# Paired PSUM banks, side items emptied by ScalarE and GpSimd, and an earlier weight load in a hybrid decoder step

**Profile.** The page is one execution under the profiler, slowest core; times in us unless marked ns, Lnnn a source line. Parts: engine busy times, 40 slices in busy tenths (PEclk is TensorE's granted clock), DMA queues, the critical chain, the costliest instruction groups (busy, mean ns, idle before and its releaser), DMA issues.

```text
span 697.5 us, 18358 instructions; the slowest of 8 cores (671.0 to 697.5 us)
## 1 busy us (share of the span) xinstructions
PE 609.8 (87%) x7726; PEld 561.7 (81%) x7726; DVE 415.1 (60%) x966; ACT 248.2 (36%) x537; POOL 277.0 (40%) x377
## 2 busy tenths in 40 slices
PE   2799998999999965779999989899999799898794
PEld 2789997998898955768888878788888688787693
DVE  3938897558695002755676745757678946523323
ACT  5813131122222114453454428163636037212202
POOL 6712599989850002564333333315252713000000
PEclk9999999699999996998999979999999979778698
DMA  8823333144423259656222104040403020303332
GB/s 261 171 76 129 115 62 81 26 86 83 94 58 68 48 167 283 152 177 107 66 94 91 69 1 158 2 156 3 157 2 127 15 109 3 123 1 122 122 103 96
DMA packets 60722, 67.33 MB, mean 97 GB/s; under 512 B 30856, under 2 KB 45064, under 8 KB 60640
## 3 DMA queue, kind: packets, MB, share of 16 engines
q1 hardware_dynamic: 55968, 65.85, 33.4%
q10 hardware_dynamic: 4672, 0.31, 0.5%
HBM read 56.61 MB, written 8.13 MB: 93 GB/s over the span
## 4 chain that ended last, share of the span: by engine, by line
PE 40%; DVE 11%; ACT 6%; DMA 3%; issue 2%; POOL 0%; DVEq 0%; SPq 0%; ACTq 0%
PE bank L1986 14%; PE bank L1980 10%; PE bank L1976 3%; PE bank L2076 3%; PE bank L2209 2%; DMA own_w_even<-in_w_in 2%; PE bank L2052 2%; PE bank L2162 1%; PE bank L2146 1%; DVE pm L1698 1%; PE bank L1994 1%; PE bank L2068 1%; DMA raw<-projected 1%; ACT L1539 1%; PE bank L2155 1%
## 5 line engine op out<-in xcount | busy, mean ns | idle before, releaser
L341 PE MATMUL proj_ps<-h_hi,w_high 128*128 128x384 f32 (+1 forms) x312 | 106.6, 342 | 0.8 <-PEq L195 0.8
L343 PE MATMUL proj_ps<-h_hi,w_low 128*128 128x384 f32 (+1 forms) x312 | 102.9, 330 | 0.0
L342 PE MATMUL proj_ps<-h_lo,w_high 128*128 128x384 f32 (+1 forms) x312 | 102.9, 330 | 0.0
L1427 POOL TENSOR_TENSOR ab_levels<-ab_t,level_masks 128x512 f32<-128x512 f32 x33 | 48.1, 1485 | 64.7 <-DVE ab_t L1778 64.7
L1980 PE MATMUL bank<-h_ext,own_w_odd 128*128 128x136 f32 (+1 forms) x384 | 60.8, 305 | 2.4 <-DVE gated L1678 2.4
L341 PEld LDWEIGHTS proj_ps<-h_hi,w_high 128*128 128x128 f32 x312 | 61.3, 196 | 1.2 <-ACT proj_out L223 1.1
L342 PEld LDWEIGHTS proj_ps<-h_lo,w_high 128*128 128x128 f32 x312 | 61.5, 197 | 0.0
L1815 DVE TENSOR_TENSOR t_t<-t_t,bank 128x256 f32<-128x256 f32 (+1 forms) x84 | 33.6, 407 | 46.7 <-PE bank L1986 46.2
L343 PEld LDWEIGHTS proj_ps<-h_hi,w_low 128*128 128x128 f32 x312 | 61.3, 197 | 0.0
L1986 PE MATMUL bank<-t_t,x_m 64*64 64x64 f32 x1312 | 56.3, 229 | 2.8 <-ACT x_m L1471 2.4
L1986 PE MATMUL bank<-t_m,ab_levels 64*64 64x64 f32 x1312 | 56.6, 230 | 1.6 <-DVE ak_t L1799 1.1
(11 more groups left out here) (344 smaller groups left out, 1334.7 us busy)
## 6 DMA issues: line engine op xcount, KB each, us to landing
own_w_odd<-in_w_in SPq DMA_DIRECT2D x5, 2048.0 KB, 10.0
own_w_even<-in_w_in SPq DMA_DIRECT2D x4, 2048.0 KB, 10.6
w_raw<-in_w_in SPq DMA_DIRECT2D x13, 512.0 KB, 4.8
own_w_even<-in_w_up SPq DMA_DIRECT2D x3, 2048.0 KB, 11.0
projected<-proj_out SPq DMA_DIRECT2D x9, 516.5 KB, 5.6
raw<-projected SPq DMA_DIRECT2D x8, 580.5 KB, 5.4
xt<-in_x_window SPq DMA_DIRECT2D x8, 512.0 KB, 9.0
s_u_chunks<-proj_out SPq DMA_DIRECT2D x4, 516.0 KB, 3.3
```

The lines of the kernel that those rows point to most:

```text
L341: pe.matmul(out, whi, xhi, start=first, stop=False)
L342: pe.matmul(out, whi, xlo, start=False, stop=False)
L343: return pe.matmul(out, wlo, xhi, start=False, stop=last)
L1427: tt(abm[n], ab, e.lv[:, n:n + 1, :].to_broadcast((P, H, C)), ALU.mult).then_inc(ev["abm"], 1)
```

**Old kernel.**

| | before |
|---|---|
| median of 3 runs | 700.59 us (698.55 to 703.13) |
| profiled execution | 699.25 us, slowest core's span 697.5 us |
| cores, span | 671.0 to 697.5 us |
| TensorE matmul, busy | 609.8 us (87%) |
| VectorE, ScalarE, GpSimd busy | 415.1, 248.2, 277.0 us |
| mean granted TensorE clock of the slowest core | 0.925 |

**Reference program.**

```python
h = rmsnorm(x, g_pre)
s5_x, s5_z, rw_p, rw_z, pl_x, pl_z, gate_cols = split(h @ w_in)
y_s5 = s5_mix(s5_x, ...)        # diagonal complex SSM, gelu, sigmoid GLU
y_rw = rwkv_mix(rw_p, ...)      # 8 heads, state s (64 x 64) each, step by step:
#   sa = s @ -kk;  s = s * w + sa (kk*a) + v k;  o = s @ r; then a group norm
y_pl = pool_mix(pl_x, ...)      # (trailing means of 2, 4, 8, 16 rows - x) @ pool_w * pool_scale
u_s5 = (y_s5 * silu(s5_z)) @ w_up_s5     # likewise u_rw, u_pl
gates = sigmoid(gate_cols)
merged = gates[0] * u_s5 + gates[1] * u_rw + gates[2] * u_pl
y = x + rmsnorm(merged @ w_o, g_post)
```

**Change tried.**

- The eight PSUM banks become four PSUM tensors of two banks each. The masks of a product, and the w sum, run over both banks in one instruction.
- The T·w products put odd heads into the other chunk's rows of their bank; ScalarE reads them there.
- Items up0, up2 and pool are copied by ScalarE into one of three side buffers; GpSimd does their arithmetic, as "side" steps in the list.
- The four weight blocks of the pool input are loaded near the end of the first stage, each after the "r" block whose room it takes. 40 parts are dealt ahead of everything in the second stage; both opening slots still end at 50 and 100 parts.
- The first gate group goes ahead of glu; tanh and key after the last mix step; pool sums in four steps; the load of the next raw tile at the last mix step.

```diff
@@ first stage, sync
                 next_block(len(blocks) - 1)
+                for m in range(WB):
+                    sp.wait_ge(r_mm, m + 1)
+                    sp.dma_start(e.own_w0[:, :].rearrange("p (m f) -> p m f", m=WB)[:, m], io["w_in"][B_PLX + m].rearrange("p k n -> p (k n)")).then_inc(e.pool_w_loaded[m], 16)
...
-GROUPS = [("in", B_RW), ("in", B_PLX), ("in", B_S5Z), ("glu", 0), ("in", B_GATE), ("in", B_GATE + 4), ("up", 0),
+GROUPS = [("in", B_RW), ("in", B_PLX), ("in", B_S5Z), ("in", B_GATE), ("glu", 0), ("in", B_GATE + 4), ("up", 0),
...
-    ("s", 0), ("mu", 0), ("X", 0, 0), ("mu", 1), ("X", 0, 1), ("XT", 0, 0), ("XT", 0, 1), ("o",), ("tanh",),
-    ("key",), ("turn", 2), ("X", 1, 0), ("X", 1, 1), ("mu", 2), ("y",), ("sq",), ("XT", 1, 0), ("lora",),
+    ("s", 0), ("mu", 0), ("X", 0, 0), ("mu", 1), ("X", 0, 1), ("XT", 0, 0), ("XT", 0, 1), ("o",),
+    ("turn", 2), ("X", 1, 0), ("X", 1, 1), ("mu", 2), ("tanh",), ("key",), ("y",), ("sq",), ("XT", 1, 0), ("lora",),
...
-START_SHARE = 50
-FIRST_SHARE = 0
+OPENING = {'lora': 7, 'ssq': 7, 'rn': 1}
+START_SHARES = {-2: 50, -1: 50}
+FIRST_SHARE = 40
...
+SIDE_KINDS = ("up0", "up2", "pool")
+SUMS_AT = [FIRST_OF[2] + n for n in (2, 3, 4, 6)]
@@ schedule
+            if part == parts_of(n) - 1:
+                if ITEMS[n][0] in SIDE_KINDS:
+                    waiting.append(n)
+                    if len(waiting) > 2:
+                        plan.append(("side", waiting.pop(0)))
+                if n in SUMS_AT:
+                    plan.append(("pool_sums", SUMS_AT.index(n)))
...
+                if s[0] in ("shift", "key", "feat", "ba"):
+                    plan.extend(("side", waiting.pop(0)) for _ in range(len(waiting)))
@@ gpsimd
+                def own(n):
+                    kind, g, m, at = ITEMS[n]
+                    u = side_out[sides.index(n) % 3]
+                    evacuated(pool, n)
...
+                    evacuated(pool, gate_items[kind, at])
+                    if kind == "up0":
+                        tt(acc[:, at, :], u, gate[:, at, :], ALU.mult).then_inc(ev["side_used"], 1)
+                    else:
+                        ch.after(tt(u, u, gate[:, at, :], ALU.mult))
+                        ch.wait()
+                        side_used(pool, ITEM_AT["up0", at])
+                        tt(acc[:, at, :], acc[:, at, :], u, ALU.add).then_inc(ev["side_used"], 1)
@@ scalar
+                    if n in sides:
+                        s = sides.index(n)
+                        if s >= 3:
+                            act.wait_ge(ev["side_used"], s - 2)
+                        copy(side_out[s % 3], region(n)).then_inc(done, 1)
+                        return
...
-                        one = copy(half(nzs[i % 2][rows], par), q4(CC[par], 1)[rows], scale=-1.0)
+                        one = copy(half(nzs[i % 2][rows], par), q4(CC[par], 1)[rows_of(side(c, par))], scale=-1.0)
@@ vector
-                    for par in (0, 1):
-                        ch.after(tt(half(tmp, par), q4(PP[par]), mask(e.pair_st), ALU.mult))
-                    for par in (0, 1):
-                        one = tt(half(ab, par), q4(PP[par], 0), mask(e.up_strict), ALU.mult)
-                    one.then_inc(ev["ab"], 1)
+                    ch.after(tt(both(tmp), q8(PP2), mask2(e.pair_st), ALU.mult))
+                    tt(both(ab), q8(PP2), mask2(e.up_strict), ALU.mult).then_inc(ev["ab"], 1)
...
-                    for par in (0, 1):
-                        tt(half(w_[rows], par), q4(CC[par])[rows], half(yks[i % 2][rows], par), ALU.add).then_inc(ev["w_sb"], 1)
+                    tt(both(w_[rows]), q8(CC2[rows]), both(yks[i % 2][rows]), ALU.add).then_inc(ev["w_sb"], 2)
@@ tensor, T·w products (side(c, par) is c for even heads, 1 - c for odd)
-                    for h in (*range(0, H, 2), *range(1, H, 2)):
+                    for h in range(H):
                         par = h % 2
-                        mm = quad(CC[par], c, c, 4 * HD + (h // 2) * HD, tts[i % 2], w_, h, **one)
+                        mm = quad(CC[par], c, side(c, par), 4 * HD + (h // 2) * HD, tts[i % 2], w_, h, **one)
```

More of the change, by code:

```diff
@@ L1112, in schedule @@
     parts = [(n, part) for n in range(len(ITEMS) - N_TAIL) for part in range(parts_of(n))]
-    plan, done, first = [], 0, 0
+    plan, done, first, waiting = [], 0, 0, []
     def deal(until):
@@ L1129, in schedule @@
         if i < 0:
-            share = START_SHARE
+            share = START_SHARES[i]
         elif i >= N - 1:
@@ L1133, in schedule @@
         else:
-            share = (len(parts) - 2 * START_SHARE - CLUMP * (N - 1) - SAMPLE_SHARE - LAST_SHARE) * count(steps) / rest
-        total, so_far = max(count(steps), 1), 0
+            share = (len(parts) - sum(START_SHARES.values()) - CLUMP * (N - 1) - SAMPLE_SHARE - LAST_SHARE) * count(steps) / rest
+        weights = OPENING if i == -2 else PRODUCTS
+        total, so_far = max(sum(weights.get(s[0], 0) for s in steps), 1), 0
         for s in steps:
@@ L1148, in schedule @@
     deal(len(parts))
+    plan.extend(("side", n) for n in waiting)
     return plan
@@ L1208, in phase_mix @@
         pooled, inv, pw = (sb(n, [P, WB, k])[:, :, :] for n, k in (("pooled", OWN), ("pool_inv", OWN), ("pool_w", P)))
+        side_out = [sb(f"side{n}", [P, OWN])[:, :] for n in range(3)]
         y_t = gate
@@ L1215, in phase_mix @@
         o_ss, o_s1, o_root, o_rstd = (sb(n, [P, k]) for n, k in (("o_ss", 4), ("o_s1", 2), ("o_root", 2), ("o_rstd", 2)))
-        bank = [ctx.enter_context(nc.psum_tensor(f"bank{i}", [P, 512], F32)) for i in range(8)]
-        FB, AA, PP, CC = bank[0:2], bank[2:4], bank[4:6], bank[6:8]
+        pairs = [ctx.enter_context(nc.psum_tensor(f"banks{i}", [P, 1024], F32)) for i in range(4)]
+        FB, AA, PP, CC = ([x[:, 0:512], x[:, 512:1024]] for x in pairs)
+        AA2, PP2, CC2 = (x[:, :] for x in pairs[1:])
         P0, P1, C0, C1 = *PP, *CC
@@ L1239, in q4, with q8, both @@
             return bk[:, 4 * C * z:4 * C * (z + 1)].rearrange("p (h t) -> p h t", h=4)
+        def q8(x, z=0):
+            return x.rearrange("p (o z h t) -> p o z h t", o=2, z=2, h=4)[:, :, z]
+        def both(x):
+            return x.rearrange("p (b o) t -> p o b t", o=2)
         def half(x, par):
@@ L1246, in rows_of, with side @@
             return slice(C * c, C * c + C)
+        def side(c, par):
+            return c if par == 0 else 1 - c
         def rows_in(j):
@@ L1266, in evacuated, with side_used @@
             eng.wait_ge(own_free[n % REGIONS], n // REGIONS + 1)
+        sides = [n for n, x in enumerate(ITEMS) if x[0] in ("up0", "up2", "pool")]
+        gate_items = {(f"up{(GROUPS[g][1] - B_GATE) // KT}", at): n for n, (kind, g, m, at) in enumerate(ITEMS) if kind == "gate"}
+        def side_used(eng, n):
+            eng.wait_ge(ev["side_used"], sides.index(n) + 1)
         def begin_state(i, c):
@@ L1324, in _ @@
                 load_raw(0)
-                load_group(1)
+                load_group(2)
                 sp.dma_start(us[:, :, 0:BUF], io["state_pool"]).then_inc(ev["small_loaded"], 16)
@@ L1337, in _ @@
                 for step in PLAN:
-                    if step[0] == "shift" and 2 <= step[1] + 1 < N:
+                    if step[0] == "mu" and step[2] == 2 and 2 <= step[1] + 1 < N:
                         load_raw(step[1] + 1)
@@ L1342, in _ @@
                         group += 1
-                    if step[0] == "pool_sums":
+                    if step == ("pool_sums", WB - 1):
                         sp.wait_ge(ev["pool_sums"], 1)
@@ L1427, in levels, with pool_sums @@
                         tt(abm[n], ab, e.lv[:, n:n + 1, :].to_broadcast((P, H, C)), ALU.mult).then_inc(ev["abm"], 1)
[L1429 to L1436, removed]
+                def pool_sums(g):
+                    if g == 0:
+                        pool.wait_ge(ev["small_loaded"], 16 * 3)
+                        for b in range(WB):
+                            evacuated(pool, ITEM_AT["pool_in", b])
+                        ch.after(pool.tensor_copy(us[:, :, BUF:BUF + NS], ux[:, :, EXT - NS:EXT]))
+                        ch.wait()
+                    for g in (g,):
                         src, ssrc = ux[:, g, BEFORE - BUF:BEFORE + OWN_P], us[:, g]
@@ L1451, in pool_sums @@
                         ch.wait()
-                    pool.sem_inc(ev["pool_sums"], 1)
+                    if g == WB - 1:
+                        pool.sem_inc(ev["pool_sums"], 1)
+                def own(n):
+                    kind, g, m, at = ITEMS[n]
+                    u = side_out[sides.index(n) % 3]
+                    evacuated(pool, n)
+                    if kind == "pool":
+                        scale = VAT["pool_scale"][0] + at
+                        evacuated(pool, n - 4)
+                        ch.after(tt(u, u, v[:, scale:scale + 1].to_broadcast((P, OWN)), ALU.mult))
+                        ch.wait()
```

(47 more changed lines are left out.)

19 lines of the change are left out of this document (8 added, 11 removed).

**After the run.** New time over old: 0.966, so faster.

The changed kernel takes 675.6 us (median of 4, 674.2 to 677.6) against 700.4 us (median of 4) before; the ratio is 0.966 (0.962 to 0.970). On a second chip it takes 681.6 us against 705.7, ratio 0.976 (0.970 to 0.982).

What follows compares the result with a forecast made beforehand. TensorE was taken to set the second stage's pace. From 700.6 us, 8.5 (T·w products), 2 (opening) and 3.5 (shorter chains) were subtracted, about 686.5; predicted 686 us, 673 to 697 in 8 of 10 cases.

Steps and rivals of the forecast that it cites:

- what TensorE saves itself: Second stage, T·w products: 272 instructions at 79 ns would cost 47 ns like the state products, counting in full, 8.5 us.
- Twenty items fewer on VectorE: Second stage: fewer VectorE items shorten chains whose TensorE waits are each a few us; part of 3.5 us.
- a sum of shorter chains: Second stage: two-bank masks and w sum, fewer VectorE items, later tanh, pool sums in four pieces; 3.5 us from TensorE's idle time.
- the strongest way to the other side: Tiles: GpSimd releases side buffers late, TensorE stalls 0.8 us at 20 items, opening gains nil; 704 us, no separate chance given.
- what the other engines save there counts only where TensorE waited for them: Second stage, 340 to 520 us: TensorE sets the pace, so other engines' savings count only at its waits; no own size.
- The opening: Second stage's start: 40 parts could fill the 13.96 us tanh wait, but the chain from lora runs exposed; 2 us, not 14.
- The wait of 14 us for tanh: Opening, first tile: 40 parts could run during this 13.96 us wait, but only 2 us would be gained.
- the shortened chain: Opening, lora to first pairwise product: exposed with ten parts left, shorter without pool input items on ScalarE; within the 2 us.
- The Silu table ahead of tanh: Opening, ScalarE: z's Silu table comes ahead of tanh, counted against the shortened chain; no own size.
- Masks and w sum over two banks: Second stage, VectorE: mask products and w sum in one instruction each shorten chains TensorE waits for; part of 3.5 us.

**Why the prediction was right on the time and wrong on most of its terms.**

The forecast of 686 us (673 to 697) came true as "faster" and in its range, but it was 10 us above the 675.6 us measured on the first chip. Of its terms, what TensorE saves itself was counted too high (8.5 us, some 3 stayed), three others too low (2, 3.5 and nothing, where about 5, 8 and 6 us came). That the errors partly cancel is luck, and so is a part of how near the sum came.

**The largest single part of the outcome is that ScalarE and GpSimd empty twenty items, two of the three kinds of up items and the pool items, in place of VectorE.** Put alone into the kernel before, this made it faster by 1.1% (ratio 0.989, 0.985 to 0.993), 7.6 us of 700; taken out of the changed kernel, it cost about 8 us by the ratios (0.988 against 0.976), with intervals that overlap. In the kernel before, VectorE reached the up items only behind the masks and the first inverse step of the next tile. Both PSUM regions were full and TensorE stood for 3.0 us on every core; on five of eight it ran at a granted clock of 0.50, its level of 1.2 GHz, for 3 to 14 us around and behind that wait. A second such wait, of 2.4 us, was followed by 10.2 us at 0.50 on all eight. Of the 8.4 us that the tiles gained from this part alone on the mean of cores (6.2 on cores 0 to 3), 2.9 were idle time and 5.5 were clock.

The forecast had this part in two places. "Twenty items fewer on VectorE" stood in a sum of shorter chains worth 3.5 us together, and what GpSimd might add, about 0.8 us at each of the 20 items, stood as the strongest way to the other side. The step that failed is how the waits were sized: "what the other engines save there counts only where TensorE waited for them" was applied to TensorE's idle time in windows of 30 and 40 us. The window of 400 to 440 us, with 4.8 us idle and a clock of 0.87, was not followed to its wait, and no term had the clock. The danger did not come: with these items alone on ScalarE and GpSimd, no wait of TensorE for an up item was left.

**"What TensorE itself saves counts in full", 8.5 us: the saving was there, the "in full" was not.** The T·w products fell from 21.4 to 11.7 us by writing alternate column halves, as the state products do. The Trainium skill, "TensorE: Matmul & The Clock Gate", section "The mechanism" of Part 3, says that tiles at different positions of the array overlap; the rows agree, 79 ns each fell to 43. The edit also makes neighbours alternate between two PSUM banks. That was not tried apart, but the state products stay in one bank and cost 44 to 47 ns, which speaks for the columns. Alone in the kernel before, the edit took 8.7 us off the products, but in the tiles busy time fell by 6.8 us and idle time rose by 3.6. Taken out of the changed kernel, it cost the tiles 2.5 us. The chain from w_z over neg_z to the state goes through ScalarE and VectorE, and the rest of a tile's order is fixed, so time taken out of one link is partly waited away at the next; the wait for neg_z rose from 2.0 to 3.8 us in the changed kernel. Some 3 us are left by the traces, and whole runs do not resolve them.

**The opening, 2 us: right in kind, too small in size.** With no parts dealt ahead, the preparation of tile 0 took 24.9 us, with 40 ahead 20.4: 4.5 us. The wait of 14 us for tanh indeed turned mostly into other waits, of 1.6 to 3.0 us, as the forecast said. Mis-sized was the shortened chain: from lora to the first pairwise product it fell from 20.3 to 14.9 us on the slowest cores. Of these 5.4 us, 3.5 lie in ScalarE's work from tanh to key_rnorm_rows, where it no longer copies pool input items in between. The Silu table ahead of tanh cost nothing to be seen: ScalarE had loaded it and then idled for 0.9 us until tanh's input came.

**The second slot had no term, and it fell from 40.0 to 34.0 us.** Before, TensorE waited there 1.9 to 8.9 us, 4.1 on the mean, for the first gate weights, which were loaded into the buffer that z frees last; the forecast did not look at waits for weights. In the changed kernel they go to a buffer that is free earlier. But this is not shown to be the cause alone: with glu ahead of the gate group again the wait did not come back, since the load was now asked for 3 us earlier anyway, and yet slot and tiles together took 7.4 us more on the mean of cores (4.3 of them in the slot). TensorE had stops there, 1.3 to 6.4 us a core, while the next 2 MB load ran close behind small stores; on three cores one load of instructions took 5.6 to 5.9 us in that stretch instead of 1.1, so it may have waited for instructions, which was not tested. So the order matters, in the traces, and by what route stays open. Nor was it tried apart what makes the first load be asked for earlier.

**Masks and w sum over two banks, a part of the 3.5 us: nothing that can be measured.** With them split again the ratio to the kernel before was 0.977, against 0.976. They shorten work that TensorE hardly waited for. The moved tanh and the pool sums in pieces, which stood in the same term, and the moved key and raw load, which stood in none, were not tried by themselves.

On the mean of cores the cuts add up: 5.0 us in the preparation of tile 0, 6.0 in the second slot, 11.0 in the tiles, less 2.9 in the rest, 19.1 us. On cores 0 to 3 the first three are 5.0, 6.4 and 10.1. The metric is the slowest core, which gained 24.8 us by the medians and 22.7 between the two profiled executions; on the second chip it was about 17 by the ratio. Whether the slowest core gains more than the mean is therefore open.

What stays open too is how the tiles' 11.0 us divide to the microsecond. The emptied items alone give 8.4 and T·w alone 3.2, which adds up to 11.6, but each of these rests on one profiled execution, and putting T·w back cost 2.5. Idle time does not add up: it fell by 2.9 us with the items alone and rose by 3.6 with T·w alone, but rose by 2.8 in the whole change, 2 more than the two together. The rest of the change costs idle time in the tiles, and which part of it was not looked for.

**What to carry to other kernels.**

When the engine that sets the pace shows a window with a clock below 1, find the waits near the fall and who ends them: taking away waits of 3.0 and 2.4 us gave 2.9 us of idle time and 5.5 more by the clock. A bank that is emptied by an engine in the middle of a long chain is such a wait, even when the engine is busy for little more than half of the time. Time saved on the engine that sets the pace is not always saved in full: look at what the next link waits for. And when weights go through two buffers in turn, ask for each load which item frees its buffer: the order of the items decides how early a load can start, not only where it is issued.

**What the runs showed of the hardware.**

- The same wait does not always bring the clock down. Of the eight cores of the kernel before, all waited 3.0 us for acc; on five the clock was 0.50 at or behind it, for some 3 to 14 us, on three not. With T·w alone it was seven of eight, with the items back on VectorE six of eight. The later wait of 2.4 us, on core 4 with 1.4 and 0.5 us idle shortly ahead of it, had 10.2 us at 0.50 behind it on all eight cores of the kernel before. In the tiles a core was at 0.50 for 14 to 44 us in that execution, which is a part of the spread between cores, 671.0 to 697.5 us.
- In the first profile of the changed kernel six cores ended at a granted clock that is neither 0.50 nor 1.00. The windows of core 4:

```profile
640.00:650.00 10.00, 10.00 (x74) 10.00 (x73) 1.80 (x6) 0.00 (x0) 0.00 (x0) 0.81 0.45 149
650.00:660.00 10.00, 7.01 (x50) 6.21 (x48) 2.51 (x6) 3.72 (x11) 0.00 (x0) 0.81 0.10 37
```

  74 instructions in 10 us at 0.81; the kernel before has 88 in 10 us at 1.00 in its last stage. The other two cores, 2 and 3, were at 1.00 for the 27 us of that place. The stage from the sample's product with alpha to the end took 73.4 us on the mean of cores in this execution and 69.8 us in the same kernel's on another chip, so the change alone does not bring it about. The Trainium skill, "TensorE: Matmul & The Clock Gate", section "Seeing it yourself", names a third state beside the two, 13/16 of 2.4 GHz, which is 0.8125 and agrees.
- A load of 2 MB took about 10 us to land at the median. With glu ahead of the gate group one such load was issued within 2 us of small stores (on core 5, 1,601 of 2,125 packets under 512 bytes in that stretch) and took 16.5 to 21.9 us on the eight cores. That does not show that the stores were the reason: in the kernel before, single loads took 17 us as well, one of them issued 14 us ahead of these stores. On all eight cores TensorE had stops in that stretch, 1.3 to 6.4 us in sum, with no wait that the profile names. On cores 4, 5 and 6 the longest load of instructions of the whole execution, 5.6 to 5.9 us against a median of 1.0 to 1.1, lies there. That the one held up the other was not tried.
